# Delta rule: the chunk inverses as 64x64 blocks in six units, with a dense product ahead of each half step

## What was changed

The inverses are made as 64x64 blocks. The 48 pairs are split into six units of eight; five levels over six units give 30 steps, each with two half steps, X = L T and T X, issued in turn so that one unit's second follows the next unit's first. A product takes rows and columns of the same half of the array, so the two chunks of a pair lie on opposite corners. Ahead of the first half step of each of the 30 there is a dense product of 128 rows by 256 columns into the same bank, overwritten by that half step. The final assembly, its between-blocks and `whole` are gone. The decays are 64 wide: ScalarE bounds them with a Relu before the exponent instead of GpSimd adding a mask. The bias loads and the gathers of keys wait for steps of the inverse. The scores take their decay in one operation instead of six.

```diff
-        W = 12 * SUB
+        UNITS, EACH = 6, NMAT // 6
+        ORDER = (0, 3, 1, 4, 2, 5)
...
+        LEVELS = 5
+        STEPS = LEVELS * UNITS
...
                 for h in range(H):
+                    sp.wait_ge(t_added, 4 * h + 3)
                     load_bias(sp, m, h, m.bias[h], m.bias_in[h])
...
                 for g in range(NPAGE):
+                    pool.wait_ge(t_added, 3 * g + 1)
                     gather_page(pool, m, m.cache_k, g, m.s_keys[:, g], m.keys_in)
...
+                for k in range(STEPS):
+                    act.wait_ge(x_done, k + 1)
+                    act.copy(columns(x, k % UNITS), ps[:, k % 4]).then_inc(x_copied, 1)
...
+                def first_level(n):
+
+                    dve.wait_ge(gram_done, n + 1)
+                    dve.tensor_tensor(lt(n), by_unit(n), lt(n), ALU.mult).then_inc(lt_done, 1)
+                    dve.wait_ge(lt_done, n + 1)
+                    dve.wait_ge(started, n + 1)
+                    dve.copy_predicated(unit(inv_t, n), over(0), lt(n)).then_inc(masked, 1)
+                    dve.wait_ge(masked, n + 1)
+                    dve.transpose(columns(inv, n), columns(inv_t, n)).then_inc(begun, 1)
+
+                def add_level(k):
+
+                    dve.wait_ge(z_done, k + 1)
+                    dve.copy_predicated(unit(inv, k % UNITS), over(k // UNITS + 1), by_unit(4 + k % 4)).then_inc(t_added, 1)
+
+                def turn_level(k):
+
+                    dve.wait_ge(t_added, k + 1)
+                    dve.transpose(columns(inv_t, k % UNITS), columns(inv, k % UNITS)).then_inc(t_turned, 1)
...
-                for g in range(4):
-                    a = g % 2
-                    last = dve.tensor_tensor(qk[group(g), :, :, a * SUB:(a + 1) * SUB], seen(g, a), m.own_decay[group(g), 0], ALU.mult)
-                for g in (0, 2):
-                    last = dve.tensor_tensor(qk[group(g), :, :, SUB:HD], seen(g, 1), m.own_decay[group(g), 1], ALU.mult)
-                last.then_inc(qk_done, 1)
+                dve.tensor_tensor(qk[:].rearrange("p e i t -> p e (i t)"), ps[:, 0:2, 0:DW // 2],
+                                  m.own_decay[:].rearrange("p e i t -> p e (i t)"), ALU.mult).then_inc(qk_done, 1)
...
+                def gram(first, second):
+
+                    for j in range(EACH):
+                        for turn in range(2):
+                            for e, n in enumerate((first, second)):
+                                p = e ^ turn
+                                c, i = divmod(EACH * ORDER[n] + j - e * NMAT // 2, PAIRS)
+                                keys = m.full[half(e), T_KB + i, c * P + p * HD:c * P + (p + 1) * HD]
+                                last = pe.matmul(ps[half(p), n, j * HD:(j + 1) * HD], keys, keys, start=True, stop=True)
+                    last.then_inc(gram_done, 2)
+
+                def lower_times_t(k):
+
+                    n = k % UNITS
+                    if k < UNITS:
+                        pe.wait_ge(begun, n + 1)
+                    else:
+                        pe.wait_ge(t_added, k - UNITS + 1)
+                    if k >= 4:
+                        pe.wait_ge(x_copied, k - 3)
+                    pe.matmul(ps[:, k % 4, 0:2 * P], m.ones[:], m.halves[:, 0:2].rearrange("p l t -> p (l t)"), start=True, stop=True)
+                    for j in range(EACH):
+                        for p in range(2):
+                            last = pe.matmul(ps[half(p), k % 4, j * HD:(j + 1) * HD], lt(n)[half(p), j], unit(inv, n)[half(p), j],
+                                             start=True, stop=True)
                     last.then_inc(x_done, 1)
...
+                def t_times_x(k):
+
+                    n = k % UNITS
+                    pe.wait_ge(x_copied, k + 1)
+                    if k >= UNITS:
+                        pe.wait_ge(t_turned, k - UNITS + 1)
+                    if k < 2:
+                        pe.wait_ge(lt_done, k + 5)
+                    if k >= 4:
+                        pe.wait_ge(t_added, k - 3)
+                    for j in range(EACH):
+                        for p in range(2):
+                            last = pe.matmul(ps[half(p), 4 + k % 4, j * HD:(j + 1) * HD], unit(inv_t, n)[half(p), j],
+                                             unit(x, n)[half(p), j], start=True, stop=True)
                     last.then_inc(z_done, 1)
...
+                for n in range(0, UNITS, 2):
+                    gram(n, n + 1)
+                for k in range(STEPS):
+                    lower_times_t(k)
+                    if k > 0:
+                        t_times_x(k - 1)
+                t_times_x(STEPS - 1)
                 q_gram()
-                pe.wait_ge(t21_act, 2)
-                pe.wait_ge(t21_dve, 2)
+                pe.wait_ge(t_added, STEPS)
                 turn_rows(0)
```

More of the change, by code:

```diff
@@ L62 @@
 NEG = -1e30
-SUB = 32
 NMAT = NC * H
-KEEP, IDENT32, MASKS, ON_BLOCK, IDENT64 = 0, 1, 2, 7, 9
+CAUSAL, IDENT, MASKS = 0, 1, 2
 SCALE = HD ** -0.5
@@ L142, in constants @@
     m.halves = put("halves", [P, 4, P])
-    m.blocks = put("blocks", [P, 3, P])
+    m.blocks = put("blocks", [P, 8, HD])
     m.causal = put("causal", [P, P])
@@ L161, in constants @@
     m.cums = put("cums", [P, NMAT])
-    m.first_cums = put("first_cums", [P, NMAT])
     m.exps = put("exps", [P, 2, NMAT])
@@ L165, in constants @@
     m.totals = put("totals", [P, NC, 2, PAIRS])
-    m.own_decay = put("own_decay", [P, 2, 2, PAIRS, SUB])
+    m.own_decay = put("own_decay", [P, 2, PAIRS, HD])
     m.s_logf = put("s_logf", [P, NPAGE, H])
@@ L185, in load_own_rows @@
         first = e * NMAT // 2 + PAIRS * (NC - 1)
-        for g in range(4):
-            line = m.rows_dram[g, first:first + PAIRS].unsqueeze(0).broadcast_to([HD, PAIRS, SUB])
-            eng.dma_start(to[e * HD:(e + 1) * HD, :, g * SUB:(g + 1) * SUB], line).then_inc(signal, 16)
+        for p in range(2):
+            line = m.rows_dram[p, first:first + PAIRS].unsqueeze(0).broadcast_to([HD, PAIRS, HD])
+            eng.dma_start(to[e * HD:(e + 1) * HD, :, p * HD:(p + 1) * HD], line).then_inc(signal, 16)
 def load_bias(eng, m, h, to, signal):
@@ L714, in off_differences @@
[L714 to L728, removed]
+                over_block = lambda v, e: v[:, e * NMAT // 2:(e + 1) * NMAT // 2].unsqueeze(2).broadcast_to([P, NMAT // 2, HD])
@@ L1151, in _ @@
                         dve.wait_ge(cum_exps, 1)
-                        dve.memset(m.first_cums[:], 0.0).then_inc(cums_copied, 1)
                         dve.tensor_scalar(m.less_beta[:], m.beta[:], -1.0, None, ALU.mult).then_inc(cums_copied, 1)
                         dve.tensor_tensor(m.beta_late[:], m.beta[:], m.exps[:, 1], ALU.mult).then_inc(beta_late_done, 1)
[L1155 to L1160, removed]
+                        dve.tensor_copy(m.cums[:], sums_of[:, 0:NMAT]).then_inc(cums_copied, 1)
+                        dve.wait_ge(cums_copied, 2)
+                        dve.sem_inc(emptied_dve, 1)
                     if s in (14, 15):
@@ L1207, in first_delta_tensors @@
     at = nc.alloc_sbuf_tensor_at
[L1208 to L1213, removed]
+    half_of_blocks = [P, NMAT // 2, HD]
+    m.decay = [at(f"decay{e}", half_of_blocks, F32, offset=O_SCR + e * ROWS_APART) for e in range(2)]
+    m.own_rows = at("own_rows", [P, PAIRS, P], F32, offset=O_SCR + NMAT // 2 * HD * 4)
+    m.rows_end = O_SCR + ROWS_APART + NMAT // 2 * HD * 4
+    assert NMAT // 2 * HD * 4 + PAIRS * P * 4 <= ROWS_APART
 ROWS_APART = 2 * ((T * 4 + 31) // 32 * 32)
@@ L1223, in delta_rule @@
     with Phase(nc) as ctx:
-        W = 12 * SUB
+        UNITS, EACH = 6, NMAT // 6
+        ORDER = (0, 3, 1, 4, 2, 5)
         put = Place(nc, "dl", m.rows_end, O_W)
         far = Place(nc, "df", O_H, O_H + PRELOADED * ITEM_BYTES)
[L1227 to L1232, removed]
+        of_blocks, of_rows, of_heads = [P, NMAT, HD], [P, H, HD], [P, 2, PAIRS, HD]
+        inv, inv_t = [put(n, of_blocks) for n in ("inv", "inv_t")]
+        late = Place(nc, "dy", far.at, far.at + NMAT * HD * 4)
+        x = far("x", of_blocks)
+        kd, vr, y = [[late(f"{n}{s}", of_rows) for s in range(2)] for n in ("kd", "vr", "y")]
+        ke = [put(f"ke{s}", of_rows) for s in range(2)]
+        qk_t = put("qk_t", of_rows)
         spread, turn_m, add_n = [[far(f"{n}{s}", of_heads) for s in range(2)] for n in ("spread", "turn_m", "add_n")]
@@ L1236, in delta_rule @@
         q_state = far("q_state", of_heads)
-        qk, qk_t = far("qk", of_heads), put("qk_t", of_rows)
-        lt, lt_off = m.diag_decay, m.off_decay
+        qk = far("qk", of_heads)
         LAST = NC - 1
@@ L1250, in delta_rule @@
-        block = lambda n, count=1: m.blocks[:].rearrange("p l t -> p (l t)")[:, n * SUB:(n + count) * SUB]
+        unit = lambda t, n: t[:, EACH * ORDER[n]:EACH * (ORDER[n] + 1)]
+        columns = lambda t, n: unit(t, n).rearrange("p n t -> p (n t)")
```

(113 more changed lines are left out.)

157 lines of the change are left out of this document (49 added, 108 removed).

## The computation

```python
lower = jnp.where(strict, jnp.einsum('nbhid,nbhjd->nbhij', kb, kc) * decay, 0.0)
eye = jnp.eye(C, dtype=jnp.float32)
tmat = lax.linalg.triangular_solve(lower + eye, jnp.broadcast_to(eye, lower.shape),
                                   left_side=True, lower=True, unit_diagonal=True)
u = tmat @ (vc * bc[..., None])
w = tmat @ (kb * jnp.exp(gcum)[..., None])
```

## Baseline

| | |
|---|---|
| median of 3 runs | 643.08 us |
| the profiled execution | 641.57 us, slowest core's span 639.7 us |
| TensorE busy | 529.4 us, 83% of the span |
| VectorE, ScalarE, GpSimd busy | 239.6, 155.1, 137.4 us |
| delta rule, first to last product of the inverses | 260.5 to 383.7 us |
| granted TensorE clock, 260 to 390 us | 0.50 |
| granted TensorE clock, 392 to 393, 393 to 420 us | 0.71, 1.00 |
| TensorE busy in 290 to 300, in 400 to 410 us | 5.34, 9.04 us |
| moved by DMA in 260 to 280, in 290 to 300 us | 218 and 258, 5 GB/s |

### Its profile

The page is one execution under the profiler, slowest core; times in us unless marked ns, Lnnn a source line. Parts: engine busy times, 40 slices in busy tenths (PEclk is TensorE's granted clock), DMA queues, the critical chain, the costliest instruction groups (busy, mean ns, idle before and its releaser), DMA issues. The chain is left out here.

```text
span 639.7 us, 17321 instructions; the slowest of 8 cores (624.0 to 639.7 us)
## 1 busy us (share of the span) xinstructions
PE 529.4 (83%) x7907; PEld 497.0 (78%) x7907; DVE 239.6 (37%) x514; ACT 155.1 (24%) x274; POOL 137.4 (21%) x119
## 2 busy tenths in 40 slices
PE   1999899999997999344555577977998999999993
PEld 1899599999987999244454477844798899999993
DVE  3764418455367913141122135635340531111113
ACT  3553533033043136300000013433301210000002
POOL 0440485211112627620000131238000000000000
PEclk9999955999996999555555557997857999999997
DMA  8570143111115240530000000047007999999300
GB/s 218 190 187 2 29 123 88 53 34 33 34 37 130 73 109 15 177 125 4 4 5 4 4 4 3 3 138 267 12 0 178 300 312 302 308 311 352 143 1 33
DMA packets 61265, 69.47 MB, mean 109 GB/s; under 512 B 6995, under 2 KB 53632, under 8 KB 61189
## 3 DMA queue, kind: packets, MB, share of 16 engines
q1 hardware_dynamic: 58603, 63.73, 33.4%
q0 software_dynamic: 2288, 4.16, 2.5%
q10 hardware_dynamic: 302, 0.49, 0.2%
HBM read 67.13 MB, written 1.31 MB: 107 GB/s over the span
## 5 line engine op out<-in xcount | busy, mean ns | idle before, releaser
L873 PE MATMUL pc_main<-h_hi,in_whi 128*128 128x342 f32 (+1 forms) x320 | 84.8, 338 | 3.5 <-DVE full L1064 3.4
L873 PE MATMUL pc_main<-h_lo,in_whi 128*128 128x342 f32 (+1 forms) x320 | 82.9, 332 | 0.0
L873 PE MATMUL pc_main<-h_hi,in_wlo 128*128 128x342 f32 (+1 forms) x320 | 82.8, 332 | 0.0
L2171 PE MATMUL mf_ps<-mf_h,st_raw 128*128 128x129 f32 x672 | 76.7, 274 | 0.0
L2171 PEld LDWEIGHTS mf_ps<-mf_h,st_raw 128*128 128x128 f32 x672 | 75.8, 191 | 0.0
L699 POOL TENSOR_TENSOR in_wlo<-in_raw,in_whi 128x1024 fp32r<-128x1024 f32 x21 | 51.0, 2434 | 111.3 <-ACT in_whi L886 111.2
L873 PEld LDWEIGHTS pc_main<-h_hi,in_whi 128*128 128x128 f32 x320 | 64.1, 217 | 4.5 <-issue 3.7
L873 PEld LDWEIGHTS pc_main<-h_lo,in_whi 128*128 128x128 f32 x320 | 64.8, 216 | 0.2 <-issue 0.2
L873 PEld LDWEIGHTS pc_main<-h_hi,in_wlo 128*128 128x128 f32 x320 | 64.7, 216 | 0.0
L1505 PE MATMUL dl_ps<-dl_x,dl_inv_t 32*32 32x32 f32 x1536 | 24.3, 236 | 21.8 <-issue 21.8
L1491 PE MATMUL dl_ps<-dl_inv,diag_decay 32*32 32x32 f32 x1536 | 24.2, 236 | 20.3 <-issue 20.3
(11 more groups left out here) (431 smaller groups left out, 860.4 us busy)
## 6 DMA issues: line engine op xcount, KB each, us to landing
in_raw<-in_w_in SPq DMA_DIRECT2D x22, 512.0 KB, 3.9
st_raw<-in_w_gate SPq DMA_DIRECT2D x11, 1024.0 KB, 14.2
st_raw<-in_w_up SPq DMA_DIRECT2D x11, 1024.0 KB, 16.4
st_raw<-in_w_down SPq DMA_DIRECT2D x11, 1024.0 KB, 14.5
ld_x<-in_x_rows SPq DMA_DIRECT2D x8, 512.0 KB, 6.4
st_raw<-in_w_out SPq DMA_DIRECT2D x4, 1024.0 KB, 9.3
bias<-c_rows SPq DMA_DIRECT2D x6, 512.0 KB, 9.8
wv_raw<-in_w_in SPq DMA_DIRECT2D x8, 195.0 KB, 8.7
```

What stands on the lines that cost most here:

```text
L873: last = pe.matmul(main[s % 2][:, g, 0:width], a[s % len(a)][:, k], c[:, k, cols], start=(k == 0 and n == 0), stop=(k == KD - 1 and n == 2))
L2171: mm = pe.matmul(ps[:, bank, f * TOK:(f + 1) * TOK], st.raw[n][:, k, f * P:(f + 1) * P], h2[:, k], start=(k == 0), stop=(k == KD - 1))
```

## Measured

Run time went down by 5.6%.

The changed kernel took 608.28 us (median of 4 runs, 605.55 to 609.25) against 643.59 us for the kernel before, run beside it (642.03 to 646.53): a ratio of 0.944, 95% interval 0.9393 to 0.9486. It is 35 us faster; 600 was forecast. Its profiled execution took 609.25 us, with spans of 598.0 to 607.5 us.

A forecast was written before the change was run, and what follows sets the result against it. TensorE was taken to bound the inverses, which would take about 82 us instead of 123, with about 2 us less in the scores: 643 - 41 - 2 = 600 us, range 588 to 622.

The forecast's parts named there:

- What bound the old inverses: Old inverses: TensorE bounds them, 4,032 matmul records at about 30.6 ns each, idle for issue 58.0 us in 31 stops.
- the stretch: First key product at 260.5 us to last product of the inverse at 383.7 us; about 82 us forecast instead of 123.
- What the change removes: Inverses: records become fewer and larger, 2,172 (96 key products, 960 of 64x64, 30 dense) instead of 4,032.
- That the clock would rise: New inverses: clock expected to go from 0.50 to 1.00, as in the chunk loop of the same 64x64 products.
- this case: Clock stays at 0.50: a step takes 4.3 us, thirty 129 us, kernel near 660 us; slower by over 0.3% given 0.05.
- The two limits, 66 us by issue and 65 us by multiplying: New inverses: two limits close together, not fully hiding each other; with the start, about 82 us instead of 123.
- The issue limit: New inverses: 2,172 records at the old issue pace, about 30.6 ns per record, take 66 us.
- The multiplying limit: Thirty steps at full clock: 1.7 us of 64x64 products plus 0.43 us dense, 2.2 us each, 65 us.
- The 0.054: Time in us of one 64x64 product on opposite corners at clock 1.00, against 0.108 at 0.50.
- the row at full clock: Profile row of twelve 64x64 products at clock 1.00: 0.81 us, about 0.2 us of it the last one's latency.
- The allowance for the start: Start of the inverses: some 10 us for key products and VectorE's six first levels, plus a few microseconds at clock 0.50.
- What follows: After the inverses: scores lose about 2 us of small operations and half-clock work; attention and feed-forward follow rigidly.

## Review

### Why the prediction came out as it did

The forecast was 600 us, faster, and 608.28 us was measured, a ratio of 0.944 to the kernel before. Its direction held; the time of a step in its sum was too small, one of its two limits did not act, and it did not say where in the stretch the gain would come.

**What bound the old inverses: right.** The prediction said that TensorE bounds the stretch, with 58 us of stops for "issue" in 31 places, and put this as 30.6 ns for each record. The stops come every 256 instructions, one burst of 128 weight loads and 128 matmuls each 3.6 us, of which TensorE works for 1.9; the instruction queue moved one packet each 3.8 us meanwhile. With 32 dense products of 0.73 us added to the old kernel, 23 us of work, the inverses took 125.4 us instead of 124.6 and the kernel 0.9937 of its time: TensorE had that much time to spare. In the same run the core with the highest clock (0.61 in the mean from 285 to 360 us) was no faster than the one that stayed at 0.50, 127.0 us against 125.7; it had 38.1 us of stops instead of 29.3. The Trainium skill (Runtime: NRT & Kernel Launch, Instruction fetch mechanics) says that instructions are refilled in blocks of 256, and that the cost of crossing a block is mostly hidden. The trace agrees with the 256, and not with the hiding: with 32x32 products a block was used up in 1.9 us and came in 3.6.

**What the change removes: right, and the main cause.** The 192 inverses of 32x32 with their assembly were 4,032 matmul records; the 96 of 64x64 are 2,172 with the dense ones. A step now has 132 instructions in 2.64 us, so a block of 256 lasts 5.1 us, longer than it takes to come, and the stops are gone: 0.4 us of 58.0. The inverses take 89.7 us instead of 124.6, 34.9 us less; what the other parts gained and lost nearly cancels against the 35 us of the whole. Where the gain lies was not in the prediction, which scaled the whole stretch. The levels, half idle before and without a gap after, fell only from 87.1 to 83.6 us: the larger products took the idle time up. The key products fell from 24.3 to 4.8 us, with a third of the records, and the 11.6 us of the blocks between went altogether. The change also moved the bias loads and key gathers away from the key products; with these started at once again, the key products took 4.8 to 9.5 us by core, so most of their 19.5 us is owed to the fewer and larger records.

**That the clock would rise: right, and needed.** It was at 0.50 for the whole of the old inverses and at 1.00 from 280 us on in the new ones (core 3). A 64x64 product costs TensorE more than a 32x32 one: at 0.50 128 records of 32x32 took 1.93 us, 15 ns each, and 32 of 64x64 took 1.67 us, 52 ns each. The latter is read at the start of the steps, timeline of the kernel after, core 3:

```profile
274.03 1.75 PE L1434 MATMUL dl_ps<-df_x,dl_inv_t 64*64 64x64 f32 x32 [2.72 <-DVE decay L1327]
275.70 1.22 PE L1415 MATMUL dl_ps<-c_halves,c_ones 128*128 128x256 f32 x2
276.85 1.54 PE L1418 MATMUL dl_ps<-dl_inv,decay 64*64 64x64 f32 x32
```

The dense product takes 1.15 us here, as on a core that stayed at 0.50 throughout (321.18 to 322.33 us in the run with each product done as two of 32 columns). A step would be 2 x 1.67 + 1.15 = 4.5 us at 0.50 against 2.64, an estimate from these rows, and thirty 135 us, longer than all of the old inverses; the prediction had 4.3 us and 129 for this case. With each 64x64 product of the steps done as two of 32 columns, five cores stayed at 0.50 and needed 247 us for the inverses, and three at 1.00 needed 142 to 145. So the gain needs both: fewer instructions, since a partly higher clock did not shorten the old stretch; and the clock, or the larger products eat the gain. The prediction gave the reason as the chunk loop's 64x64 products, which had raised the clock by themselves; without the dense products it rose just so.

**The two limits, 66 us by issue and 65 us by multiplying, to be taken together: the step that missed.** The prediction expected the longer of two times, somewhat lengthened by the other, and an allowance for the start. The issue limit did not act: it was scaled from a mean of busy and idle time per record, and in these runs the stops came only where TensorE used 256 instructions up in less than the 3.6 us in which they came. The multiplying limit was too small. Thirty steps were put at 65 us and took 79, at 2.64 us each. The timeline of the kernel after, core 3, over one step:

```profile
300.38 0.70 PE L1415 MATMUL dl_ps<-c_halves,c_ones 128*128 128x256 f32 x2
...
301.01 1.15 PE L1418 MATMUL dl_ps<-dl_inv,decay 64*64 64x64 f32 x32
...
301.99 1.10 PE L1434 MATMUL dl_ps<-df_x,dl_inv_t 64*64 64x64 f32 x32
...
303.02 0.70 PE L1415 MATMUL dl_ps<-c_halves,c_ones 128*128 128x256 f32 x2
```

The dense product was estimated at 0.43 us by its columns; here it takes 0.63 us, and leaving all 30 out saved 18.8 us of the inverses, 0.63 us each. The rest of the step is 2.01 us, where 32 products at 0.054 us were to be 1.7: the 0.98 us from the first half step's start to the second's are 16 products at 0.061. The 0.054 is half of what was read at clock 0.50; the row at full clock holds 22 of 24 records, and 0.2 us was taken off it by estimate, so it could not fix the value. The allowance for the start (17 us over the steps' 65) was meanwhile too large; the inverses but for the steps' 79 us cost 10.5 us. From the first key product to the last product of the inverses 123 us was to become 82 and became 88.6, so this part gave about 6 us less than forecast. That is most of the 8 us between forecast and time; what follows gave 1.8 us more than forecast, and 3.1 us were lost ahead of the delta rule and behind it, where nothing was put.

**What follows: right in kind.** Scores and chunk loop lost 3.8 us where 2 were forecast; they now begin at clock 1.00 and one operation does what six did, and the shares of the two were not parted. That the later stages follow rigidly held within 2 us for six cores. Core 7 took 4.6 us more than before, and core 3, the slowest, took 223.4 us from the delta rule to its end, against 214.5 before, with the clock at 0.50 from 420 to 450 us (0.66 on that core in the same part before). One core that is 6 to 11 us longer than most in this part is also in the executions without the dense products (core 5), with split products (core 6), with unspread loads (core 7) and in that of the kernel before with 128 dense products (core 7, 225.1 us against 214 to 216), so it is not put down to the change; what makes it was not found.

**What was not seen:** that the dense products could be left out. Without them the kernel took 592.42 us, 0.9093 of the kernel before (0.897 to 0.9217), and the clock held. The change is worth 16 to 19 us less than it could be, by the times and by the inverses, because of a part that the clock did not need.

### What to carry to other kernels

Count instructions where TensorE works in small products. Here, where the idle time came as "issue" stops every 256 instructions, a partly higher clock and 23 us of added work changed nothing, and fewer and larger products did. Look stage by stage at what they give: where a larger product costs as much as the idle time that it removes, as in the levels here, little is left. Add work of known length to such a stretch: what it absorbs is what another limit hides. And measure the kernel with its clock-keeping products left out before keeping them; work that is dense by itself may hold the clock alone.

### What the runs showed of the hardware that was not expected

- A busy TensorE doesn't mean a full clock. With a dense 128-column product ahead of every twelve 32x32 ones it was busy for 100.00 of 100 us and the clock was granted at 0.50 throughout. The Trainium skill (TensorE: Matmul & The Clock Gate, What's actually happening) says that the clock is low by default and that activity releases it; here a busy share of 100% in the profile went with the low clock on all eight cores.
- One kernel, in one execution, can have both levels. With the 64x64 products split by columns cores 0, 3 and 5 ran the inverses at 1.00 and the other five at 0.50, 142 to 145 us against 247, and which cores had the short spans changed from execution to execution. What parted them was not found.
- A product of 64 rows by 64 weights costs the same for 32 columns as for 64: 29.5 ns per record and 30.6 at clock 1.00. At 0.50 64 records of 32 columns took 3.43 us, 54 ns each, and 32 of 64 columns 1.67 us, 52 ns each. Nothing is saved by fewer columns there.
